# State space: one drive product and one output product a group, with exchanges of partition halves on VectorE

**Profile.** The page is one execution under the profiler, slowest core; times in us unless marked ns, Lnnn a source line. Parts: engine busy times, 40 slices in busy tenths (PEclk is TensorE's granted clock), DMA queues, the critical chain, the costliest instruction groups (busy, mean ns, idle before and its releaser), DMA issues. The chain is left out here.

```text
span 992.1 us, 12625 instructions; the slowest of 8 cores (979.4 to 992.1 us)
## 1 busy us (share of the span) xinstructions
PE 874.8 (88%) x4506; PEld 719.0 (72%) x4506; DVE 509.7 (51%) x1176; ACT 426.4 (43%) x715; POOL 272.5 (27%) x275
## 2 busy tenths in 40 slices
PE   5779969389999999999999479898989898897888
PEld 4558757268888888888888348687778677786776
DVE  3669834563344333334443443746746756751783
ACT  3664734554333333344344232452553553452440
POOL 1301581401100000011000127356456475520000
PEclk9799999689999999999999755999999999899889
DMA  6836557652324242442322393433433553314931
GB/s 181 292 123 226 198 187 257 201 160 86 128 76 141 94 152 81 131 138 76 128 87 85 112 226 90 90 78 83 114 77 94 111 123 91 69 22 158 357 142 43
DMA packets 64582, 131.76 MB, mean 133 GB/s; under 512 B 5848, under 2 KB 36312, under 8 KB 61032
## 3 DMA queue, kind: packets, MB, share of 16 engines
q1 hardware_dynamic: 60568, 117.41, 39.2%
q0 software_dynamic: 3952, 13.55, 4.7%
HBM read 96.14 MB, written 34.80 MB: 132 GB/s over the span
## 5 line engine op out<-in xcount | busy, mean ns | idle before, releaser
L826 POOL TENSOR_TENSOR ke_x_rest<-key_xT,ke_x_lead 128x1024 fp32r<-128x1024 f32 x16 | 38.7, 2417 | 292.8 <-ACT ke_x_lead L927 292.8
L1606 ACT ACTIVATE at_probs<-at_st 128x512 f32<-128x512 f32 (+1 forms) x96 | 49.5, 526 | 146.6 <-PE at_st L1475 79.7
L1704 DVE TENSOR_REDUCE at_chunk_max<-at_s 128x1 f32<-128x512 f32 x96 | 64.9, 689 | 82.0 <-PE at_s L1445 49.1
L1475 PE MATMUL at_st<-at_q,at_k 67*128 67x64 f32 (+7 forms) x512 | 105.7, 344 | 1.2 <-DVEq L1718 1.2
L113 PE MATMUL ow_blk<-ow_w_rest,ow_x_lead 128*128 128x512 f32 (+1 forms) x176 | 73.4, 417 | 33.5 <-DVE ow_w_rest L511 33.5
L1492 PE MATMUL at_o<-at_probs,at_v 128*66 128x64 f32 (+3 forms) x512 | 98.3, 330 | 4.5 <-issue 4.5
L1475 PEld LDWEIGHTS at_st<-at_q,at_k 67*128 67x128 f32 (+1 forms) x512 | 86.1, 213 | 7.9 <-DVEq L1718 1.7
L511 DVE SCALAR_TENSOR_TENSOR ow_w_rest<-ow_w_raw,gain,ow_w_lead 128x512 fp32r<-128x512 f32 (+1 forms) x88 | 62.0, 767 | 42.9 <-ACT ow_w_lead L424 42.7
L1492 PEld LDWEIGHTS at_o<-at_probs,at_v 128*66 128x66 f32 x512 | 63.0, 152 | 20.6 <-issue 11.2
L114 PE MATMUL ow_blk<-ow_w_lead,ow_x_lead 128*128 128x512 f32 (+1 forms) x176 | 72.0, 409 | 0.0
L115 PE MATMUL ow_blk<-ow_w_lead,ow_x_rest 128*128 128x512 f32 (+1 forms) x176 | 71.6, 407 | 0.0
(11 more groups left out here) (377 smaller groups left out, 2114.5 us busy)
## 6 DMA issues: line engine op xcount, KB each, us to landing
ow_w_raw<-in_w_own SPq DMA_DIRECT2D x40, 512.0 KB, 7.1
me_w_raw<-in_w_mix SPq DMA_DIRECT2D x10, 1024.0 KB
key_xT<-in_xT SPq DMA_DIRECT2D x16, 512.0 KB, 5.5
ke_x_tok<-in_x SPq DMA_DIRECT2D x16, 512.0 KB
key_w<-in_w_key SPq DMA_DIRECT2D x24, 256.0 KB, 4.0
scratch_fv<-ke_fv_out SPq DMA_DIRECT2D x16, 264.0 KB, 2.9
scratch_mv<-ke_mv_out SPq DMA_DIRECT2D x16, 264.0 KB, 2.1
at_v<-scratch_fv SPq DMA_DIRECT2D x4, 1056.0 KB, 7.9
```

What stands on the lines that cost most here:

```text
L826: pool.tensor_tensor(x_rest[:, t % 2, :, :], xT[:, t % 2, :, :], x_lead[:, t % 2, :, :].bitcast(F32), ALU.subtract).then_inc(x_split, 1)
L1475: ins = nc.tensor.matmul(out, k[0:f, ks].bitcast(F32), q[0:f, qs].bitcast(F32), start=True, stop=not diagonal)
L1606: nc.scalar.activation(probs[:, n % RING, 0:cols], st_ps[n % ST][:, 0:cols], ACT.Exp).then_inc(probs_ready, 1)
L1704: v.tensor_reduce(chunk_max[r, i % 2, t, w:w + 1], s_ps[use % 2][r, :], AX.X, ALU.max).then_inc(s_out, 1)
```

**Old kernel.**

| | before |
|---|---|
| time, median of 3 | 997.72 us (997.37 to 1006.35) |
| profiled execution, its time | 993.99 us |
| its span, core 2 (slowest of 8) | 992.1 us |
| PE, PEld busy | 874.8 us (88%), 719.0 us (72%) |
| DVE busy | 509.7 us (51%) |
| ACT busy | 426.4 us (43%) |
| POOL busy | 272.5 us (27%) |
| mean granted TensorE clock, cores 0 to 7 | 0.894 to 0.927 |

**Computes.**

```python
bu_re = jnp.einsum('bsgc,gnc->bsgn', uf, bb_re)
bu_im = jnp.einsum('bsgc,gnc->bsgn', uf, bb_im)
...
_, _, x_re, x_im = lax.associative_scan(_ssm_combine, (a_re_full, a_im_full, bu_re, bu_im), axis=1)
y = (jnp.einsum('bsgn,gcn->bsgc', x_re, c_re.astype(jnp.float32))
     - jnp.einsum('bsgn,gcn->bsgc', x_im, c_im.astype(jnp.float32)))
```

**Change tried.** Per group one drive product is left, that of `hT` (one set of `h_rows`, made on GpSimd, transposed on TensorE and copied by ScalarE once). Two groups share a bank and a phase. VectorE multiplies the bank by the cosines over all partitions, and the two halves by the sines, reading one half of the partitions and writing the other (the second times -1). The scans are as many as before. At the own steps VectorE makes `xc` in five operations a pair of groups, with the sine's products written into the other half and then subtracted or added; one output product with `ca1` takes the place of two, and `g2` falls away. The scans move from phases 7, 8, 9, 10 to 8 and 10, the drive products from 6, 7, 8, 9 to 6 and 7.

```diff
-        h_rows = m.sb("h_rows", [P, 2, GB, P])
-        hT = m.sb("hT", [P, 2, GB, P])
+        h_rows = m.sb("h_rows", [P, GB, P])
+        hT = m.sb("hT", [P, GB, P])
         ca1 = m.sb("ca1", [P, 2, GB, (STEP + 1) * GC])
-        g2 = m.sb("g2", [P, 2, GB, STEP * GC])
...
-        drive, drive2 = (m.sb(n, [P, NC_]) for n in ("drive", "drive2"))
-        z = m.sb("z", [P, NC_ + 1])
-        xc = m.sb("xc", [P, 2, GB, OS])
+        drive, drive2 = (m.sb(n, [P, 2, NC_]) for n in ("drive", "drive2"))
+        z = m.sb("z", [P, 2, NC_ + 1])
+        xc, xs = (m.sb(n, [P, GB, OS]) for n in ("xc", "xs"))
+        re, im = slice(0, NS), slice(NS, P)
...
@@ -1400,14 +1400,12 @@
 
                 def drive_rows(i):
                     pool.wait_ge(k_done, i)
-                    rows(i, h_rows[:, 0, :, :], pr[:, :, 1:], pi[:, :, 1:], STEP, bb1, bb2, ALU.add, h_rows_ready)
-                    rows(i, h_rows[:, 1, :, :], pi[:, :, 1:], pr[:, :, 1:], STEP, bb1, bb2, ALU.subtract, h_rows_ready)
+                    rows(i, h_rows[:, :, :], pr[:, :, 1:], pi[:, :, 1:], STEP, bb1, bb2, ALU.add, h_rows_ready)
 
                 def output_rows(i):
                     if i >= 2:
                         pool.wait_ge(ss_done, i - 1)
                     rows(i, ca1[:, i % 2, :, :], pr, pi, STEP + 1, c1, c2, ALU.add, c_rows_ready)
-                    rows(i, g2[:, i % 2, :, :], pr[:, :, 0:STEP], pi[:, :, 0:STEP], STEP, c2, c1, ALU.subtract, c_rows_ready)
...
+                def turn_rows(i):
+                    pe.wait_ge(h_rows_ready, i + 1)
+                    pe.wait_ge(u_ready, 2 * i + 1)
+                    pe.wait_ge(gel_copied, i // 2)
                     for g in range(GB):
-                        ins = nc.tensor.transpose((bank_a, bank_b)[j][:, g * P:(g + 1) * P], h_rows[:, j, g, :], ident[:, :])
+                        ins = nc.tensor.transpose(bank_a[:, g * P:(g + 1) * P], h_rows[:, g, :], ident[:, :])
                     ins.then_inc(h_turned, 1)
...
                 def toeplitz(i):
-                    pe.wait_ge(c_rows_ready, 2 * i + 1)
-                    pe.wait_ge(h_ready, 2 * i + 1)
+                    pe.wait_ge(c_rows_ready, i + 1)
+                    pe.wait_ge(h_ready, i + 1)
                     for g in range(GB):
-                        ins = nc.tensor.matmul(bank_a[0:GC, g * P:(g + 1) * P], h_rows[:, 0, g, P - GC:P], ca1[:, i % 2, g, GC:P + GC], start=True, stop=True)
+                        ins = nc.tensor.matmul(bank_a[0:GC, g * P:(g + 1) * P], h_rows[:, g, P - GC:P], ca1[:, i % 2, g, GC:P + GC], start=True, stop=True)
                     ins.then_inc(k_done, 1)
...
-                def drive_of(i, g):
-                    if g == 0:
-                        pe.wait_ge(h_ready, 2 * i + 2)
-                    elif g == 1:
+                def drive_of(i, pair):
+                    if pair == 0:
+                        pe.wait_ge(h_ready, i + 1)
+                        pe.wait_ge(u_ready, 2 * i + 2)
+                    else:
                         pe.wait_ge(k_copied, i + 1)
-                    else:
-                        pe.wait_ge(drive_used, GB * i + g - 1)
-                    for j in range(2):
-                        ins = nc.tensor.matmul((bank_b, bank_a)[g % 2][:, j * NC_:(j + 1) * NC_], hT[:, j, g, :],
+                    for e in range(2):
+                        g = 2 * pair + e
+                        ins = nc.tensor.matmul((bank_b, bank_a)[pair][:, e * NC_:(e + 1) * NC_], hT[:, g, :],
                                                uT[:, g, :, :].rearrange("p h c -> p (h c)"), start=True, stop=True)
                     ins.then_inc(driven, 1)
 
                 def outputs(i):
-                    pe.wait_ge(drive_used, GB * i + 3)
-                    pe.wait_ge(x_ready, 2 * GB * (i + 1))
+                    pe.wait_ge(drive_used, 2 * i + 1)
+                    pe.wait_ge(x_ready, 2 * (i + 1))
                     pe.wait_ge(shifted, 16 * (i + 1))
                     pe.wait_ge(u_own_ready, i + 1)
-                    pe.wait_ge(c_rows_ready, 2 * i + 2)
                     for g in range(GB):
                         out = bank_b[0:OS, g * P:(g + 1) * P]
                         nc.tensor.matmul(out, u_own[:, g, :], toep[:, :, g, :], start=True, stop=False)
-                        nc.tensor.matmul(out, xc[:, 0, g, :], ca1[:, i % 2, g, 0:P], start=False, stop=False)
-                        ins = nc.tensor.matmul(out, xc[:, 1, g, :], g2[:, i % 2, g, :], start=False, stop=True)
+                        ins = nc.tensor.matmul(out, xc[:, g, :], ca1[:, i % 2, g, 0:P], start=False, stop=True)
                     ins.then_inc(ss_done, 1)
...
                     for ph, work in ((14, turn_outputs), (0, lambda i: turn_inputs(i, 0)), (3, lambda i: turn_inputs(i, 1)),
-                                     (4, lambda i: turn_rows(i, 0)), (5, lambda i: turn_rows(i, 1)), (5, toeplitz),
-                                     (6, lambda i: drive_of(i, 0)), (7, lambda i: drive_of(i, 1)), (8, lambda i: drive_of(i, 2)),
-                                     (9, lambda i: drive_of(i, 3)), (12, outputs)):
+                                     (4, turn_rows), (5, toeplitz), (6, lambda i: drive_of(i, 0)), (7, lambda i: drive_of(i, 1)),
+                                     (12, outputs)):
...
                     nc.scalar.activation(uT[:, 2 * j:2 * j + 2, :, :].rearrange("p g h c -> p (g h c)"), (bank_a, bank_b)[j][:, :],
                                          ACT.Copy).then_inc(u_ready, 1)
...
-                def turned_rows(i, j):
-                    act.wait_ge(h_turned, 2 * i + j + 1)
-                    nc.scalar.activation(hT[:, j, :, :].rearrange("p g n -> p (g n)"), (bank_a, bank_b)[j][:, :], ACT.Copy).then_inc(h_ready, 1)
+                def turned_rows(i):
+                    act.wait_ge(h_turned, i + 1)
+                    nc.scalar.activation(hT[:, :, :].rearrange("p g n -> p (g n)"), bank_a[:, :], ACT.Copy).then_inc(h_ready, 1)
...
-                own_steps = lambda x: x.rearrange("p (j c) -> p j c", j=NCH)[:, :, NC_ // NCH - STEP:]
-                by_chunk = lambda x: x.rearrange("p (j c) -> p j c", j=NCH)
-
-                def turn_back(i, g):
-
-                    bank = (bank_b, bank_a)[g % 2]
-                    dve.wait_ge(driven, GB * i + g + 1)
+                own_steps = lambda x: x.rearrange("p e (j c) -> p e j c", j=NCH)[:, :, :, NC_ // NCH - STEP:]
+                by_chunk = lambda x: x.rearrange("p e (j c) -> p e j c", j=NCH)
+
+                def turn_back(i, pair):
+
+                    bank = (bank_b, bank_a)[pair][:, :].rearrange("p (e c) -> p e c", e=2)
+                    gs = slice(2 * pair, 2 * pair + 2)
+                    dve.wait_ge(driven, 2 * i + pair + 1)
                     dve.wait_ge(waves_ready, 2 * i + 2)
-                    st.do(tt(drive[:, :], bank[:, 0:NC_], cos_t[:, g, 1:TC], ALU.mult))
-                    tt(drive2[:, :], bank[:, NC_:], sin_t[:, g, 1:TC], ALU.mult).then_inc(drive_used, 1)
-
-                def scan(i, g):
-
-                    dve.wait_ge(drive_used, GB * i + g + 1)
+                    st.do(tt(drive[:, :, :], bank, cos_t[:, gs, 1:TC], ALU.mult))
+                    st.do(tt(drive2[re, :, :], bank[im], sin_t[im, gs, 1:TC], ALU.mult))
+                    v.scalar_tensor_tensor(out=drive2[im, :, :], in0=bank[re], scalar=-1.0, in1=sin_t[re, gs, 1:TC],
+                                           op0=ALU.mult, op1=ALU.mult).then_inc(drive_used, 1)
+
+                def scan(i, pair):
+
+                    at, gs = i * GB + 2 * pair, slice(2 * pair, 2 * pair + 2)
+                    dve.wait_ge(drive_used, 2 * i + pair + 1)
                     st.join()
-                    st.then(tt(drive[:, :], drive[:, :], drive2[:, :], ALU.add))
-                    at = i * GB + g
-                    dve.wait_ge(x_ready, 2 * at)
-                    st.then(v.tensor_tensor_scan(z[:, 1:NC_ + 1], mag8[:, at:at + 1].to_broadcast([P, NC_]),
-                                                 drive[:, :], 0.0, ALU.mult, ALU.add))
-                    if g == 0:
+                    st.then(tt(drive[:, :, :], drive[:, :, :], drive2[:, :, :], ALU.add))
+                    for e in range(2):
+                        st.do(v.tensor_tensor_scan(z[:, e, 1:NC_ + 1], mag8[:, at + e:at + e + 1].to_broadcast([P, NC_]),
+                                                   drive[:, e, :], 0.0, ALU.mult, ALU.add))
+                    st.join()
+                    if pair == 0:
                         dve.wait_ge(ss_done, i)
-                    for j, wave in enumerate((cos_t, sin_t)):
-                        tt(by_chunk(xc[:, j, g, :]), own_steps(z[:, 0:NC_]), own_steps(wave[:, g, 0:NC_]), ALU.mult).then_inc(x_ready, 1)
+                    steps = own_steps(z[:, :, 0:NC_])
+                    cos_own, sin_own = (own_steps(wave[:, gs, 0:NC_]) for wave in (cos_t, sin_t))
```

(27 more changed lines are left out.)

**Effect.** New time over old: 0.9856, so faster.

The changed kernel took 984.71 us (median of 4 runs, 982.17 to 989.79) against 999.56 us (997.37 to 1006.35), a ratio of 0.9856 with a 95% interval from 0.9815 to 0.9896: 1.4% faster, 14.9 us less. The profiled execution took 985.58 us, with a span of 983.9 us on its slowest core, core 0. A few executions of any of these kernels are some per cent longer at a lower clock; the medians in us include them, and the ratios and their intervals leave them out.

What follows compares the result with a forecast made beforehand. The prediction took TensorE to set the pace in the attention stage: 28 us leaving its queue in 8 rounds, less 4 us for scan bursts, gave 24 us less, about 973 us, range 963 to 987.

Steps and rivals of the forecast that it cites:

- TensorE's removed work: Attention stage: halved drive products and transposes, one of three output products gone; 4.3 us a round, taken as 3.5, 28 in all.
- The step that failed: Attention stage: TensorE, busy 36.73 us of a 40 us stretch, sets the pace, so 28 us leaving its queue shorten the kernel.
- the largest term: Drive products on TensorE: half of them removed, put at 2.2 us a round.
- VectorE's added work: Rotation and own-step products: 1.7 and 0.8 us more a round; VectorE's 25.94 us become about 28 of 36, under TensorE.
- The scans in bursts: Scans two at a time, in bursts of over 5 us, with window maxima waiting behind; 4 us taken off the gain.
- The way to the other side: Bursts delay maxima; TensorE waits about 2 us for a window bank in 16 pairs; near 1000 us; slower by over 1%: 0.04.

**Why the prediction was right in direction and too large in size.**

Forecast was 973 us, 24 us less, with a range from 963 to 987; measured were 984.7 us, 14.9 us less, inside the range.

- **TensorE's removed work was sized rightly.** Half of the drive products, a third of the output products and half of the transposes were put at 3.5 us a round, 28 us in all. The attention stage holds 26.5 us less of TensorE's work at full clock (264.9 to 238.4 us).
- **The step that failed: that what leaves TensorE's queue leaves the time, because TensorE is the busier engine in a 40 us stretch.** That is an average over steps with two limits. In the blocks of the scans and the one behind them VectorE sets the pace (busy 92.8 of 96.8 us in seven rounds, TensorE's matmuls idle for 15 of them), and half of the drive products, the largest term with 2.2 of 4.3 us a round, stood there. **The main cause of the measured outcome is this: about half of TensorE's removed work turned into waits for VectorE and low clock behind them** (in the profiled pair 7.4 us more idle and some 15 us of low clock for 26.5 us of removed work). With TensorE's products alone left out, VectorE and GpSimd untouched, the kernel took 0.9871 of its time, 12.9 us less for 24.5 us of TensorE's work. With TensorE's products put back as repeats in the changed kernel it took 0.9984. The changed kernel without its scans, with the same TensorE stream, went on from 0.9856 to 0.9637: about 22 us for 26 us of VectorE work, which shows that VectorE's queue is on the path.
- **Where the loss falls is shown less well.** With the drive products alone left out the kernel took 0.9965 of its time, 3.5 us less for 12.3 us of TensorE's work (the interval reaches from 8.7 us less to 1.7 more); with the transposes and the output products alone left out, which stand where TensorE sets the pace, 0.9916, 8.4 us less for 9.9 us (5.1 to 11.8). These intervals overlap, and by the median core instead of the slowest they are 7.8 and 11.8 us less. So the second kind of product pays better than the first in both measures, but by how much is open. In the profile of the changed kernel the waits lie behind the scans' new places: the blocks with the output products, from which 5.8 us of work left, grew from 36.9 to 39.8 us in seven rounds, with 5.1 us idle for 0.3, while the two steps that hold no drive products any more fell from 43.9 to 27.6 us.
- **VectorE's added work: mis-sized, in the kernel's favour.** Forecast were 2.5 us more a round. Its busy time over the kernel did not grow (509.7 and 508.8 us). The products at the own steps take 0.22 us and not 0.4: before, they took 0.19 us with GpSimd idle and 0.57 in the mean beside one of its operations, and after the change none ran beside one. Sums and scans run faster for the same reason, since GpSimd lost two of four sets of rows: over the eight cores 112 of 256 scans ran beside it before and 40 after (the mean of a scan fell from 1077 to 844 ns in the same stretch). The wide rotation products took 0.69 us each for a bound of 0.84, so they added 0.8 us a round and not 1.7. In the time this gain is not seen: with TensorE's work put back it came to 0.9984 of the kernel before, whose interval (0.9946 to 1.0022) holds 1.
- **The scans in bursts: 4 us was taken off for them, and no such cost was found.** With the same products put back as repeats, VectorE working on two groups at a time took 0.9984 of the kernel before. With TensorE's stream thinned, the old order, group by group, took 0.9871 and the new one 0.9856. The changed kernel with VectorE's work cut group by group again took 1.0056, about 20 us more. That form has about 12 us more of VectorE work in narrower operations, so the order and the amount were not told apart.
- **Left out of the forecast: the clock.** Waits don't cost their length alone: with a wait of 3.83 us on core 0 the clock fell to its low level for 6.8 us. The time at the 1.2 GHz level rose from 62.7 to 94.9 us of the attention stage in the profiled pair, some 15 us lost. About three quarters of the rise lie ahead of the second round, in a stretch that differs from profile to profile (22.6 to 47.9 us at the low level in eight kernels). How much of the timed difference is the clock was not isolated. Without the scans the low level held 44.9 us (21.4 us behind the second round's start, for 47.2 with them), so the thinner stream alone doesn't bring it; it went down together with the waits for VectorE.
- **The way to the other side** was that TensorE waits 2 us for a bank behind each of the 16 pairs of scans, up to 1000 us. Single waits of 2.5 to 3.9 us are there, but as 33.1 us idle for 25.7 before, not 32 us more.

**What to carry to other kernels.**

Read the busy shares by the step of the schedule, not by a stretch that holds a whole round: a product removed from a step where another engine is over 95% busy can become idle time, there or in a later step, and here low clock behind it. Sort the terms of a sum by the step in which they stand, and test with the removed work split by place. When VectorE sets the pace of a step, count its operations before spreading them evenly: 12 products of 256 columns for 6 of 512, with the sums cut likewise and the scans spread over four steps, came with a kernel 2% slower, though which of these made it slower was not told apart.

**What the runs showed of the hardware.**

**A VectorE operation with two inputs in SBUF (the on-chip memory of 128 partitions) takes longer beside GpSimd.** The sum of two 512-column tiles and the scans, on core 0 after the change, from VectorE's timeline, and GpSimd's at the same time:

```profile
635.27 1.80 DVE L1745 TENSOR_TENSOR at_drive<-at_drive 128x512 f32<-128x512 f32 x1
637.11 1.27 DVE L1747 TENSOR_TENSOR_SCAN at_z<-at_par,at_drive 128x256 f32<-128x256 f32 x2
...
643.49 0.69 DVE L1745 TENSOR_TENSOR at_drive<-at_drive 128x512 f32<-128x512 f32 x1
...
```

```profile
635.25 1.27 POOL L1398 TENSOR_TENSOR at_h_rows<-at_tmp 128x512 f32<-128x512 f32 x1
```

The sum took 1.80 us when GpSimd's operation had begun 0.02 us ahead of it, and 0.69 us at 643.49, with GpSimd idle. Over the eight cores and the whole stage the scans took 0.66 to 0.70 us with GpSimd idle and 1.43 to 1.69 us beside it. The rotation's products, which read a bank and a tile, took 0.68 to 0.69 us either way. The Trainium skill ("SBUF — State Buffer", SBUF: two separate sides) says that VectorE and GpSimd share a pair of ports, which one instruction locks for its whole length, and that a VectorE operation with two inputs in SBUF meets a GpSimd operation that reads SBUF there; the trace agrees.

**Operations on half of the partitions are no cheaper.** The rotation's product took 0.69 us on 128 and on 64 partitions (512 columns), the own-step ones 0.22 us on both (64 columns). Reading one half of the partitions and writing the other costs nothing extra: 0.22 us at 849.43 us, and 0.22 us at 850.18, where both are the same half.

**TensorE can stay at the low level through a busy stretch.** Windows of core 0 (busy time by engine, clock), after the change and then before:

```profile
596.00:602.00 6.00, 6.00 (x21) 4.51 (x20) 3.01 (x6) 0.49 (x1) 4.71 (x4) 0.50 1.17 318
602.00:608.00 6.00, 6.00 (x28) 5.43 (x27) 0.07 (x1) 2.73 (x5) 5.77 (x4) 0.50 0.24 58
...
```

```profile
596.00:602.00 6.00, 6.00 (x19) 4.20 (x19) 2.96 (x5) 0.57 (x2) 3.14 (x3) 0.50 0.94 192
602.00:608.00 6.00, 5.70 (x38) 5.00 (x36) 1.76 (x2) 2.76 (x6) 5.66 (x5) 0.86 0.67 214
608.00:614.00 6.00, 6.00 (x45) 4.90 (x44) 4.22 (x7) 2.77 (x6) 5.74 (x5) 1.00 0.26 52
...
```

Both kernels run the same instructions up to there, matmuls on end without a gap. Before, the clock rose at 603.6 us; after, at 621.5 us, having been low since 566.9, and with no gap over 0.12 us between matmuls from 590 on. In the profile before, six of eight cores had the full clock back by 605 us; in the profile after, none by 617. The instructions ahead of that are ones that the change does not touch, so the change isn't shown to be its cause; why the clock rose at different times is open.
